# The second norm's scale: weight sums moved from TensorE to VectorE in chunks 28 to 35

**Trace summary.** One profiled execution on the slowest core, in us unless ns is written; L12 is line 12 of the kernel. 1 busy time (PEld: TensorE's weight loads), 2 busy tenths in 40 slices (PEclk: granted clock), 3 DMA queues, 4 the chain that ended last, 5 costly groups with the idle time before them and its releaser, 6 DMA issues.

```text
span 986.3 us, 18811 instructions
## 1 busy us (share of the span) xinstructions
PE 964.1 (98%) x7795; PEld 908.4 (92%) x7795; DVE 759.3 (77%) x1138; ACT 519.6 (53%) x728; POOL 18.1 (2%) x23
## 2 busy tenths in 40 slices
PE   6899999999999999999999999999999999999997
PEld 3699899999998999999989999999999899999997
DVE  2559899976686788889885798999668678888634
ACT  3483366557345566654245644665843555665432
POOL 5000000000000000000000000000000000000001
PEclk9999999999999999999999999999999999999999
DMA  9976355556694555957994534444769545555551
GB/s 313 326 234 224 107 185 169 183 181 233 232 362 130 172 182 196 346 173 280 395 338 129 161 113 139 140 132 132 236 228 377 162 155 187 171 184 182 191 171 43
DMA packets 140979, 202.05 MB, mean 205 GB/s; under 512 B 3416, under 2 KB 114148, under 8 KB 140900
## 3 DMA queue, kind: packets, MB, share of 16 engines
q1 hardware_dynamic: 140564, 200.68, 60.6%
q10 hardware_dynamic: 336, 0.21, 0.1%
HBM read 199.83 MB, written 1.05 MB: 204 GB/s over the span
## 4 chain that ended last, share of the span: by engine, by line
PE 92%; DVE 5%; DMA 1%; ACT 1%; issue 0%; SPq 0%; DVEq 0%
PE PB L1472 20%; PE PB L1474 19%; PE PB L1473 19%; PE PB L1495 2%; PE PB L1496 2%; PE PB L1497 2%; PE SC L1472 2%; PE SC L1474 2%; PE SC L1473 2%; PE MI L1425 2%; DMA ada_pre<-in_ada_w 1%; PE ST L1451 1%; PE ST L1532 1%; PE OB L1474 1%; PE TR L1474 1%; PE SC L1628 1%
## 5 line engine op out<-in xcount | busy, mean ns | idle before, releaser
L965 DVE TENSOR_TENSOR wL<-raw,wH 128x2048 fp32r<-128x2048 f32 (+3 forms) x152 | 323.0, 2126 | 91.2 <-ACT wH L677 86.9
L1472 PE MATMUL PB<-hH,wH 128*128 128x256 f32 x1360 | 389.9, 287 | 1.0 <-DVE wL L965 1.0
L1474 PE MATMUL PB<-hH,wL 128*128 128x256 f32 x1360 | 384.7, 283 | 0.0
L1473 PE MATMUL PB<-hL,wH 128*128 128x256 f32 x1360 | 384.7, 283 | 0.0
L677 ACT ACTIVATE wH<-raw 128x2048 fp32r<-128x2048 f32 (+3 forms) x152 | 268.4, 1783 | 117.6 <-DMA raw<-in_w_down 52.6
L1472 PEld LDWEIGHTS PB<-hH,wH 128*128 128x128 f32 x1360 | 260.7, 192 | 8.1 <-issue 6.6
L1473 PEld LDWEIGHTS PB<-hL,wH 128*128 128x128 f32 x1360 | 260.8, 192 | 0.8 <-issue 0.7
L1474 PEld LDWEIGHTS PB<-hH,wL 128*128 128x128 f32 x1360 | 260.7, 192 | 0.0
L1074 DVE SCALAR_TENSOR_TENSOR buf<-G,vec,buf 128x256 f32<-128x256 f32 x240 | 98.2, 478 | 0.3
L1274 DVE SCALAR_TENSOR_TENSOR ups<-PB,vec,ups 128x254 f32<-128x254 f32 (+1 forms) x176 | 72.6, 474 | 18.1 <-ACT ups L836 18.1
L844 ACT ACTIVATE gH<-ups 128x512 f32 (+1 forms) x22 | 13.9, 632 | 86.6 <-DVE ups L1281 86.6
(11 more groups left out here) (282 smaller groups left out, 1686.6 us busy)
## 6 DMA issues: line engine op xcount, KB each, us to landing
raw<-in_w_in SPq DMA_DIRECT2D x48, 1024.0 KB, 5.4
raw<-in_w_up SPq DMA_DIRECT2D x44, 1024.0 KB, 5.2
ada<-in_ada_w SPq DMA_DIRECT2D x40, 1024.0 KB, 8.7
raw<-in_w_down SPq DMA_DIRECT2D x22, 1024.0 KB, 5.0
ada_pre<-in_ada_w SPq DMA_DIRECT2D x8, 1024.0 KB, 13.5
raw<-in_w_o SPq DMA_DIRECT2D x8, 1024.0 KB, 8.6
raw<-in_w_out_diff SPq DMA_DIRECT2D x4, 1024.0 KB, 5.7
raw<-in_w_out_conv SPq DMA_DIRECT2D x4, 1024.0 KB, 6.8
```

Source lines behind the costliest of these rows:

```text
L965: dve.tensor_tensor(wL[s][:, 0:size], raw[s][:, 0:size], wH[s][:, 0:size].bitcast(F32), ALU.subtract).then_inc(w_lo[s], 1)
L1472: pe.matmul(out, a, xh(k), start=first and k == 0, stop=False, skip_group_check=True)
L1473: pe.matmul(out, a, xl(k), start=False, stop=False, skip_group_check=True)
L1474: ins = pe.matmul(out, b, xh(k), start=False, stop=last and k == kt - 1, skip_group_check=True)
```

**Timings so far.**

- Median of three runs: 987.82 us
- Profiled execution: 988.11 us, span 986.3 us
- TensorE busy: 964.1 us (98%)
- VectorE busy: 759.3 us (77%)
- ScalarE busy: 519.6 us (53%)
- TensorE on the chain that ended last: 92%
- Matmuls with `ada` tiles (L1425) on that chain: 2%
- DMA: 202.05 MB, mean 205 GB/s

**Task.**

```python
c_act = jax.nn.silu(c)
for l in range(DEPTH):
    mod = (c_act @ ada_w[l] + ada_b[l])[:, None, :]
    sh1, sc1, gt1, sh2, sc2, gt2 = jnp.split(mod, N_MOD, axis=-1)
    h = rms_norm(x, norm1_g[l]) * (1.0 + sc1) + sh1
    x = x + gt1 * token_mixer(h, ...)
    h = rms_norm(x, norm2_g[l]) * (1.0 + sc2) + sh2
    x = x + gt2 * conv_gated_mlp(h, ...)
return rms_norm(x, final_g)
```

**Modification.** In both layers the four tiles of `sc2` no longer go through TensorE's steps. They are loaded behind chunks 28, 30, 34 and 36 into four places whose tensors are dead at that time (`late_ws`), VectorE multiplies each of their eight rows with c and adds it to the sum in chunks 28, 29, 33 and 35 (`late_steps`), the last sum goes into the query latents' place, and TensorE collects it behind chunk 39 with eight matmuls (`reduce_late`, sixteen records). The eviction for q = 2 falls away. Steps of layer 0 for q = 1 move from behind chunks 23 and 27 to 22 and 25.

```diff
@@ -104,12 +104,17 @@
 ADA_PART = 4
 ADA_PARTS = [2, 3, 4, 5]
 ADA_ONCE, ADA_GAP, ADA_CHUNKS = 8, 12, 16
-ADA_STEPS = [1, 4, 7, 10, 14, 18, 23, 27, 31, 33, 35, 37] + [None] * 4
-ADA_LOADS = [n + 1 for n in ADA_STEPS[:ADA_GAP]] + [39, 40, 42, 41]
+ADA_STEPS = [1, 4, 7, 10, 14, 18, 22, 25] + [None] * 8
+ADA_LOADS = [n + 1 for n in ADA_STEPS[:ADA_ONCE]] + [None] * 4 + [39, 40, 42, 41]
 ADA_BUF = [0] * ADA_GAP + [1, 2, 3, 0] * 2
-ADA_EVICT_AT = {12: 0, 29: 1, 39: 2, UP + 4 * UP_LOOPS: 3}
+ADA_EVICT_AT = {12: 0, 29: 1, UP + 4 * UP_LOOPS: 3}
 ADA_REDUCE_AT = {12: 0, 29: 1, 39: 2, UP + 4 * UP_LOOPS + 1: 3}
 assert len(ADA_STEPS) == ADA_CHUNKS and UP + 4 * UP_LOOPS == 59
+
+
+
+LATE_Q = 2
+LATE_LOADS, LATE_STEPS = [28, 30, 34, 36], [28, 29, 29, 29, 33, 33, 35, 35]
 
 
 
@@ -125,12 +130,12 @@
     late = 4 * (a >= ADA_CHUNKS)
     if ADA_BUF[a]:
         return l * 5 + 1 + late
-    return l * 9 + (a + 1 if a < ADA_GAP else 13 + late)
+    return a + 1 if a < ADA_ONCE else l * 5 + 9 + late
 
 
 def sum_loads(b):
 
-    return (1 if SUM_BUF[b] else 13) + b // 4 + 1
+    return (1 if SUM_BUF[b] else 9) + b // 4 + 1
 
 
 def ada_order(l, q):
@@ -140,12 +145,12 @@
 
 def ada_evicts(l, q):
 
-    return {0: l * 4 + 1, 1: 2, 2: l * 3 + 3, 3: l * 3 + 4}[q]
+    return {0: l * 3 + 1, 1: 2, 3: l * 2 + 3}[q]
 
 
 def ada_done(l, q):
 
-    return {0: l * 16 + 4, 1: 8, 2: l * 12 + 12, 3: l * 12 + 16}[q]
+    return {0: l * 12 + 4, 1: 8, 3: l * 8 + 12}[q]
 
 
 V_N1, V_N2, V_ADAB, V_QG, V_KVG, V_CB, V_LNG, V_LNB, V_SUB, V_FB = 0, 8, 16, 64, 67, 69, 73, 77, 81, 82
@@ -318,6 +323,9 @@
         oBL = sb("oBL", [P, HEADS_D, T], F32R, mix)
         oAH = sb("oAH", [P, HEADS_M // 2, T], F32R, mix)
         oAL = sb("oAL", [P, HEADS_M // 2, T], F32R, mix)
+        early_u = ExitStack()
+        ada_u = sb("ada_u", [P, 2, 1024], F32, early_u)
+        early_u.close()
         uH = sb("uH", [P, CT, T], F32R, mix)
         uL = sb("uL", [P, CT, T], F32R, mix)
         latq = sb("latq", [P, QT + KVT, T], F32, mix)
@@ -338,6 +346,8 @@
         ada = [ada0] + [sb(f"ada{i}", [P, 2, 1024], F32, late_ada) for i in (1, 2, 3)]
         late_ada.close()
         mix.close()
+        late_ws = [ada_u, ada[0], ada[1], ada[2]]
+        late_sum = latq[:, 0:CT, :].rearrange("p k t -> p (k t)")
 
 
         lat = buf[:, 0:QT + KVT, :]
@@ -393,6 +403,7 @@
         ada_in = [sem(f"ada_in{i}") for i in range(4)]
         ada_used, ada_out = sem("ada_used"), sem("ada_rows_out")
         ada_sum = sem("ada_summed")
+        late_in, late_added = [sem(f"late_in{i}") for i in range(4)], sem("late_added")
         ada_pre_in = [sem(f"ada_pre_in{i}") for i in range(2 * GROUPS)]
         pre_used, pre_out, pre_full, pre_read = (
             sem(n) for n in ("group_products", "group_rows_out", "group_collected", "group_added"))
@@ -497,8 +508,10 @@
             def load_ada(l, a):
 
                 part, i = ADA_PARTS[a // ADA_PART % len(ADA_PARTS)], a % ADA_PART
-                if 0 < a < ADA_CHUNKS:
-                    sp.wait_ge(ada_used, l * 12 + (a if a < ADA_GAP else a - 3))
+                if 0 < a < ADA_ONCE:
+                    sp.wait_ge(ada_used, a)
+                elif ADA_GAP <= a < ADA_CHUNKS:
+                    sp.wait_ge(late_added, 8 * (l + 1))
                 elif a:
                     sp.wait_ge(ada_sum, 2 * (a - ADA_CHUNKS + 9))
                 if a < ADA_CHUNKS:
@@ -528,7 +541,7 @@
 
                 part, i = SUM_PARTS[b // ADA_PART], b % ADA_PART
                 if b < ADA_PART:
-                    sp.wait_ge(ada_used, ADA_GAP + b + 1)
+                    sp.wait_ge(ada_used, ADA_ONCE + b + 1)
                 else:
                     sp.wait_ge(ada_sum, 2 * (b - 3))
                 at = SUM_BUF[b]
@@ -536,8 +549,18 @@
                              ada_v[:, (LAYERS - 1) * DT + 2 * i:(LAYERS - 1) * DT + 2 * i + 2,
                                    1024 * part:1024 * (part + 1)]).then_inc(ada_in[at], 16)
 
+            def load_late(l, i):
+
+                part = ADA_PARTS[LATE_Q]
+                if i == 1 and l == 0:
+                    sp.wait_ge(ada_used, ADA_ONCE)
+                sp.dma_start(late_ws[i][:, :, :],
+                             ada_v[:, l * DT + 2 * i:l * DT + 2 * i + 2, 1024 * part:1024 * (part + 1)]).then_inc(late_in[i], 16)
+
             def ada_behind(l, n):
 
+                if n in LATE_LOADS:
+                    load_late(l, LATE_LOADS.index(n))
                 a = ADA_LOADS.index(n) if n in ADA_LOADS else None
                 if a is not None and a >= ADA_ONCE:
                     load_ada(l, a)
@@ -933,10 +956,10 @@
             for b in range(4):
                 dve.wait_ge(s_xtr, b + 1)
                 dve.tensor_copy(xT[:, 2 * b:2 * b + 2, :].rearrange("p k t -> p (k t)"), DN[b][:, :]).then_inc(x_ready, 2)
-            def ada_end(part, order, source):
+            def ada_end(part, order, source, apart=1):
 
                 dve.wait_ge(mi_full, order)
-                dve.tensor_tensor(mod[:, part * DT:(part + 1) * DT], MI[:, 0:DT],
+                dve.tensor_tensor(mod[:, part * DT:(part + 1) * DT], MI[:, 0:apart * DT:apart],
                                   source[:, V_ADAB + part * DT:V_ADAB + (part + 1) * DT], ALU.add).then_inc(mi_read, 1)
 
             dve.wait_ge(s_cst, 16)
@@ -1217,14 +1240,35 @@
                     if n == WO - 2:
                         merged_low(l, n)
 
+            def late_steps(l, n):
+
+                for j in range(8):
+                    if LATE_STEPS[j] != n:
+                        continue
+                    i, row = divmod(j, 2)
+                    w, c = late_ws[i][:, row, :], c_col[:, j, 0:1]
+                    dve.wait_ge(late_in[i], 16 * (l + 1))
+                    if j == 0:
+                        ins = dve.tensor_scalar(w, w, c, None, ALU.mult)
+                    else:
+                        dve.wait_ge(late_added, 8 * l + j)
+                        old = late_ws[(j - 1) // 2][:, 0, :]
+                        to = late_ws[i][:, 0, :]
+                        if j == 7:
+                            dve.wait_ge(ln_lo, l + 1)
+                            to = late_sum
+                        ins = dve.scalar_tensor_tensor(to, w, c, old, ALU.mult, ALU.add)
+                    ins.then_inc(late_added, 1)
+
             def ada_work(l, n):
 
+                late_steps(l, n)
                 for at, q in ADA_REDUCE_AT.items():
                     if at + 1 == n and q == 1:
                         if l < LAYERS - 1:
                             ada_end(ADA_PARTS[q], ada_order(l, q), vec)
                     elif at + 1 == n:
-                        ada_end(ADA_PARTS[q], ada_order(l, q), vec)
+                        ada_end(ADA_PARTS[q], ada_order(l, q), vec, 2 if q == LATE_Q else 1)
                         if q == 2:
                             dve.wait_ge(mi_read, ada_order(l, q))
                             link(dve.scalar_tensor_tensor(gs[:, 1, :], mod[:, 4 * DT:5 * DT], 1.0, vec[:, V_N2:V_N2 + DT],
@@ -1436,6 +1480,15 @@
                                     stop=True, skip_group_check=True)
                 ins.then_inc(mi_full, 1)
 
+            def reduce_late(l):
+
+                after(mi_read, l * 6 + LATE_Q)
+                after(late_added, 8 * (l + 1))
+                for m in range(DT):
+                    ins = pe.matmul(MI[:, 2 * m:2 * m + 2], late_sum[:, m * P:(m + 1) * P], ones[:, 0:2], start=True, stop=True,
+                                    skip_group_check=True)
+                ins.then_inc(mi_full, 1)
+
             def reduce_ada(evicts):
 
                 after(ada_out, evicts)
@@ -1646,15 +1699,15 @@
                 if q == 1:
                     if l < LAYERS - 1:
                         reduce_ada(ada_evicts(l, q))
+                elif q == LATE_Q:
+                    reduce_late(l)
                 elif q is not None:
                     reduce_ada(ada_evicts(l, q))
                 if n in SUM_REDUCE_AT:
                     if l < LAYERS - 1:
                         reduce_sums(SUM_REDUCE_AT[n])
                 a = ADA_STEPS.index(n) if n in ADA_STEPS else None
-                if a is not None and a >= ADA_ONCE:
-                    ada_step(l, a)
-                elif a is not None:
+                if a is not None:
                     if l < LAYERS - 1:
                         ada_step(l, a)
 
```

**Outcome.** New time over old: 0.9938, so faster.

The changed kernel takes 982.12 us, the median of four runs (981.04 to 982.64), against 987.92 us for the kernel before in the same comparison: a ratio of 0.9938 with a 95% interval of 0.9926 to 0.995. That is 5.8 us less, with an interval of 4.9 to 7.3 us. The profiled execution took 982.01 us.

What follows compares the result with a forecast made beforehand. TensorE was taken to bound the kernel: 9.5 us of steps removed less 2.1 us for the collection is 7.4 us; with 1.7 us back for VectorE, 987.8 - 7.4 + 1.7 = 982.1 us, range 979.8 to 984.8.

Steps and rivals of the forecast that it cites:

- The main cause: Six chunks before the output projection: TensorE bounds the kernel and loses eight weight-column steps, four per layer, 9.5 us.
- The price of a step: On TensorE's chain: 0.99 us held plus a following matmul of 0.32 instead of 0.12 us, about 1.19 us per step.
- a longer first product behind it: Matmul behind a step on TensorE's chain: takes 0.32 us where its neighbours take 0.12, counted into the step.
- TensorE would run into VectorE for a moment: Chunk 35: with TensorE's steps gone products come earlier, so VectorE can set the pace; 1.7 us back for both layers.
- The collection: New collection on TensorE: 1.84 us against the old 0.79 us, so two layers lose 2.1 us.
- What VectorE gives back: Chunk 35: two sums, 2.57 us, meet idle times of 0.25 and 1.45 us; about 0.9 us per layer over, 1.7 us counted.
- chunk 33 was to take its sums for nothing: Chunks 28, 29 and 33: VectorE's idle time before the next split or read takes up the sums.
- The strongest way to the other side: Chunks 33 and 35: VectorE has no room, eight sums cost TensorE 10.3 us, giving 990.7 us; slower has chance 0.06.

**Why the prediction's time came out, and which of its terms did not.**

**The main cause, as forecast.** TensorE sets the time, and the change takes eight steps from it, in each of which TensorE multiplies a 1 MB tile of condition weights with c. Measured between the attention output of chunk 31 and the collection (the matmuls that turn the finished sum into the vector), TensorE needs 53.95 us in the second layer before the change and 49.78 us after it (53.94 and 49.72 in the first). With the steps put back beside the new sums the stretch is 53.94 us again in both layers. So the eight steps are the gain in that stretch: 8.4 us net of what VectorE's sums give back.

**The price of a step was set a little too high.** The prediction took 1.19 us: 0.99 us of the step and 0.20 us for a longer first product behind it, 9.5 us for eight. The stretch with the sums cut to one column is 49.55 us in both layers, so a step costs (53.95 - 49.55) / 4 = 1.10 us and eight cost 8.8 us. Place by place in the second layer, against the kernel before, the steps behind chunks 31, 33, 35 and 37 are worth 1.17, 1.19, 1.03 and 1.20 us, so the price holds at three places of four. It was read at the fourth, chunk 35, and there it fails: the longer product follows the attention output and stays without the step (0.31 us). Another 0.20 us per layer is lost at the first product of the output projection, which now starts 0.1 us behind VectorE's read of the product buffer, in the kernel before 1.2 us behind it. That TensorE would run into VectorE for a moment once the steps were gone was forecast, but for chunk 35.

**The collection was set too high as well, by two measures mixed.** The prediction took 1.84 us from a collection of the same form in the down projection, less 0.79 us for the old one, 2.1 us for both layers. But 1.84 us is the length of the records in the timeline, and 0.79 us is time on the chain. On the chain of the kernel before, the collection in the down projection takes 1.68 us:

```profile
471.52 1.68 PE MI L1435 x16
```

The new one takes 1.68 us on the chain too, and 1.84 us by its records. So the loss is 2 x 0.89 = 1.8 us, and the profile before had the number. With one matmul instead of eight in the collection, each layer's path became 1.57 us shorter, so it lies on the path all but whole, as forecast.

**What VectorE gives back was set too high, and in the wrong chunk.** The prediction counted idle time in chunk 35 against its two sums and left 0.9 us per layer over, 1.7 us in all, while chunk 33 was to take its sums for nothing. With the sums cut to one column the stretch shrank by 0.23 us in the second layer and 0.17 us in the first: 0.4 us in all. In the second layer the loss sits in chunk 33, where the first product after the transposes came 0.47 us behind them with whole sums and 0.24 us without. In chunk 35 the read of the product came later too, and TensorE did not wait for it: from the product after the transposes on, the way to the collection is 35.5 us with whole sums and with one column. The sums in chunks 28 and 29 cost nothing either. The step that failed is to take VectorE's lateness in its own order of work for TensorE's. What counts is the moment at which TensorE wants the buffer back.

**Why the time was right all the same.** The terms measured are 8.8 - 1.8 - 0.4 = 6.6 us; the prediction's were 9.5 - 2.1 - 1.7 = 5.7 us. The medians say 5.8 us, with an interval of 4.9 to 7.3 us that holds both. The two profiles are 6.1 us apart by their spans (986.3 and 980.2), and 0.54 us of what is missing lies ahead of the marks: the kernel before reaches chunk 31 of the first layer at 235.21 us, the changed one at 235.75, with as much TensorE work up to there. It arises at the start, ahead of all that the change touches: one and the same product near 46 us starts at 45.64 us before and at 46.31 after, and the two steps that moved within layer 0 give 0.1 us of this back. 6.6 - 0.54 = 6.1 us, the difference of the spans. The gain by parts is thus shown in the traces. That 982.1 us came out to the digit is luck: with the terms as measured the same sum gives 987.8 - 6.6 = 981.2 us, and terms that were off in opposite directions and the place of a run's start made up the rest.

**The strongest way to the other side** was that VectorE has no room in chunks 33 and 35. It did not come: no sum waited for its load, and all sums together cost 0.4 us. But it was near. With six sums per layer made a second time, two more in each of chunks 29, 33 and 35 and 15.4 us of VectorE in all, the kernel took 1000.1 us, 18 us more than with them once. TensorE then waited 4.34 us in chunk 33 and 1.90 us in chunk 35 of the second layer, and ran at 1.2 GHz (granted clock 0.50) for some 5.9 us behind the first wait.

**What stays open.** With the sums cut to one column the median was 980.92 us, 1.2 us under the changed kernel's, of which the two layers' stretches show 0.4 us. The ratios' intervals overlap, so the other 0.8 us is not shown to be an effect of anything. Why the start of a run varies was not tested.

**What to carry to other kernels.**

When work goes from the engine that sets the time to one with idle time, price the gain as the difference between two equal marks on the chain, not as the removed instructions plus whatever looks longer beside them. Price the loss at the buffer: ask when the engine that sets the time wants back what the other engine reads, and leave room there, since VectorE's share of busy time (79% of the span here) says nothing of it. Take both numbers of a difference from the same measure: time on the chain and the length of a record differed by 0.16 us for the same matmuls here. And leave a margin: making six of the eight sums per layer a second time turned a gain of 6 us into a loss of 12.

**What the hardware showed that was not expected.**

A wait of 4.34 us on TensorE cost more than itself. It came in chunk 33 of the second layer when six sums per layer were made twice. The granted clock was 0.50 in the four microseconds behind it, and the products stood 0.21 us apart instead of 0.12 until 734.70 us, some 5.9 us; this is the step from 2.4 to 1.2 GHz. Ahead of the wait TensorE had run without idle time at 1.00. The wait of 3.67 us in the first layer was followed by a slow stretch too: the products came 0.12 us apart for 0.9 us and then 0.21 us apart for 3.2 us, at a granted clock of 0.53. The waits of 1.90 us behind full work did not do this: the products behind 746.01 start 0.12 us apart. The Trainium skill, in "TensorE: Matmul & The Clock Gate", section "HAM oscillation — how this bites in real kernels", says that waits for a DMA between bursts of products throw TensorE back to half its rate. This trace shows the same behind a wait for VectorE, with 0.50.

The start of a run differs more than the change's smaller terms. Five profiles with as much TensorE work ahead of chunk 31 of the first layer reach it at 235.21 us (before), 235.75 (after), 236.29 (sums of one column), 234.80 (steps back) and 234.77 (one matmul in the collection), 1.5 us apart. The granted clock from 25 to 50 us was 0.93 before and 0.86 after:

```profile
25.00:50.00 25.00, 22.16 (x165) 17.30 (x166) 13.36 (x24) 10.54 (x16) 0.53 (x1) 0.93 0.97 326
```

```profile
25.00:50.00 25.00, 22.93 (x160) 18.36 (x160) 13.62 (x24) 10.79 (x16) 0.50 (x1) 0.86 0.93 317
```

The first row is the kernel before, the second the kernel after, with the stretch and its length, then busy us and count of TensorE, weight loads, VectorE, ScalarE and GpSimd, then the granted clock, DMA share and GB/s. In the latest of the five, at 236.29 us, the clock was 0.86 from the start of the span to 50 us. For terms under 1 us, marks within the trace decide and medians do not.
